# A modulation vector moved from TensorE's narrow products to GpSimd and ScalarE

### What does this kernel compute?

```python
x = first_block(x, ...)            # two layers: attention, then _swiglu
mod = jax.nn.silu(c) @ w_ada + b_ada          # c: (1, 1024), w_ada: (1024, 6144)
sh1, sc1, g1, sh2, sc2, g2 = jnp.split(mod[:, None, :], 6, axis=-1)
h = rms_norm(x, norm_mix_g) * (1.0 + sc1) + sh1
...
def _swiglu(h, w_gate, w_up, w_down):
    return (jax.nn.silu(h @ w_gate) * (h @ w_up)) @ w_down
```

### What was edited?

The modulation's weights arrive transposed: a tile holds 128 outputs on the partitions and the 1024 inputs along the row. The condition comes as 128 equal rows. GpSimd multiplies a tile with these rows in place, ScalarE copies the product in place with a sum along the row into one column of `adac`, and no narrow product is left on TensorE. The condition's silu, on 128 x 1024 in place of 128 x 8, moves from the start to just before the first feed-forward layer. ScalarE's loops in parts 0 and 1 take two hidden tiles per turn.

```diff
 # SyncE
-                eng.dma_start(araw[s][:, :, :], src).then_inc(ada_land[s], 16)
+                eng.dma_start(araw[s][:, :], src).then_inc(ada_land[s], 16)
...
+                if which == 0:
+                    eng.dma_start(cs[:, :], c_row).then_inc(in_c, 16)
 # ScalarE
+            def sum_ada(j, s):
+                eng.wait_ge(ada_times, j + 1)
+                eng.activation(araw[s][:, :], araw[s][:, :], ACT.Copy, accum_out=col(adac, j)).then_inc(ada_sum, 1)
...
+                    if which < 2 and part < 2:
+                        with eng.Fori(0, nt // 2) as w:
+                            for s in range(2):
+                                unit(2 * w + s)
+                                sum_ada(2 * w + j + s, s)
...
                     if part < len(PARTS) - 1:
-                        with eng.Fori(u, u + KD // 2) as v:
-                            split_hi(v + 1, 0)
-                            split_hi(v + 1, 1)
+                        with eng.Fori(0, KD // 2) as w:
+                            for s in range(2):
+                                split_hi(w + u + 1, s)
+                                if which < 2 and part == 0:
+                                    sum_ada(2 * w + j + s, s)
...
-            eng.activation(cs[:, :], vec[:, V_C:V_C + KD], ACT.Silu).then_inc(cs_ready, 1)
...
+            eng.wait_ge(in_c, 16)
+            eng.activation(cs[:, :], cs[:, :], ACT.Silu).then_inc(cs_ready, 1)
             ffn(0, yh, lambda u: residual(u, Q_MID, V_MIX1, V_KV))
 # GpSimd
-            def fold_ada(j, s):
+            def times_ada(j, s):
                 eng.wait_ge(ada_land[s], 8 * (j + 2 - s))
-                wait(eng, ada_sum, j)
-                eng.tensor_tensor(aprod[:, :, :], araw[s][:, :, :], cs[:, :].unsqueeze(2).to_broadcast([P, KD, P]),
-                                  ALU.mult).then_inc(ada_fold, 1)
-                for m, half in enumerate((4, 2)):
-                    eng.wait_ge(ada_fold, 3 * j + m + 1)
-                    eng.tensor_tensor(aprod[:, 0:half, :], aprod[:, 0:half, :], aprod[:, half:2 * half, :],
-                                      ALU.add).then_inc(ada_fold, 1)
-                eng.wait_ge(ada_fold, 3 * j + 3)
-                wait(eng, ada_mm, j - 1)
-                eng.tensor_tensor(asum[s][:, :], aprod[:, 0, :], aprod[:, 1, :], ALU.add).then_inc(ada_sum, 1)
+                eng.tensor_tensor(araw[s][:, :], araw[s][:, :], cs[:, :], ALU.mult).then_inc(ada_times, 1)
 # TensorE
-            def modulation(j, s):
-                eng.wait_ge(ada_sum, j + 1)
-                eng.matmul(col(M, j), asum[s][:, :], ones[:, 0:1], start=True, stop=True).then_inc(ada_mm, 1)
```

More of the change, by code:

```diff
@@ L131, in loop, with build_program @@
         body(i)
-def build_program(nc, x_t, const_d, vec_d, stream, ada_w, out_t):
+def build_program(nc, x_t, const_d, vec_d, stream, ada_w, c_row, out_t):
     with ExitStack() as ctx:
@@ L156, in build_program @@
         modc = sb("modc", [P, 48])
-        cs = sb("cs", [P, KD])
+        cs = sb("cs", [P, D])
+        adac = sb("adac", [P, 2 * ADA_TILES])
         small = sb("small", [P, 32])
@@ L180, in build_program @@
             gs, us, si, af = [sb(n, [P, SEQ], F32, r) for n in ("gs", "us", "si", "af")]
-            araw = [sb(f"araw{s}", [P, KD, P], F32, r) for s in range(2)]
-            aprod = sb("aprod", [P, KD, P], F32, r)
-            asum = [sb(f"asum{s}", [P, P], F32, r) for s in range(2)]
+            araw = [sb(f"araw{s}", [P, D], F32, r) for s in range(2)]
         PADC = CONF_K - 1
@@ L194, in build_program @@
         O = ctx.enter_context(nc.psum_tensor("O", [P, SEQ], F32))
-        M = Z[BANKS - 1]
         in_vec, in_con = sem("in_vec"), sem("in_con")
@@ L233, in build_program @@
         ada_land = [sem("ada_land0"), sem("ada_land1")]
-        ada_fold, ada_sum, ada_mm = sem("ada_fold"), sem("ada_sum"), sem("ada_mm")
+        in_c = sem("in_c")
+        ada_times, ada_sum = sem("ada_times"), sem("ada_sum")
         modc_ready, gmc_ready, y_ready = sem("modc_ready"), sem("gmc_ready"), sem("y_ready")
@@ L289, in load_ada @@
                 wait(eng, ada_sum, j - 1)
-                src = ada_w[j] if isinstance(j, int) else ada_w[bass.ds(j, 1)].rearrange("a p k c -> (a p) k c")
-                eng.dma_start(araw[s][:, :, :], src).then_inc(ada_land[s], 16)
+                src = ada_w[j] if isinstance(j, int) else ada_w[bass.ds(j, 1)].rearrange("a p c -> (a p) c")
+                eng.dma_start(araw[s][:, :], src).then_inc(ada_land[s], 16)
             at = 1
@@ L481, in ffn, with unit @@
                 for part, nt in enumerate(PARTS):
-                    with eng.Fori(u, u + nt) as v:
-                        n = v - u
+                    def unit(n):
+                        v = n + u
                         split_hi(v + 1, 0)
@@ L498, in ffn @@
                             eng.activation(tile(hid, n), csb[:, :], ACT.Copy).then_inc(a_hi, 1)
-                    u, f = u + nt, f + nt
-                    if part < len(PARTS) - 1:
-                        with eng.Fori(u, u + KD // 2) as v:
-                            split_hi(v + 1, 0)
-                            split_hi(v + 1, 1)
+                    j = ADA_TILES * which + (PARTS[0] + KD) * part
+                    if which < 2 and part < 2:
[3 more added lines that the diff above has]
+                                sum_ada(2 * w + j + s, s)
+                    else:
+                        with eng.Fori(0, nt) as n:
+                            unit(n)
+                    u, f, j = u + nt, f + nt, j + nt
+                    if part < len(PARTS) - 1:
+                        with eng.Fori(0, KD // 2) as w:
[3 more added lines that the diff above has]
+                                    sum_ada(2 * w + j + s, s)
                     else:
@@ L912, in _ @@
             eng.tensor_tensor(gfe[:, :], vec[:, V_FIN:V_FIN + KD], vec[:, V_FIN:V_FIN + KD], ALU.mult).then_inc(gfe_sum, 1)
-            eng.wait_ge(ada_mm, half)
-            eng.tensor_tensor(modc[:, 0:half], M[:, 0:half], vec[:, V_ADA:V_ADA + half], ALU.add).then_inc(modc_ready, 1)
+            eng.wait_ge(ada_sum, half)
+            eng.tensor_tensor(modc[:, 0:half], adac[:, 0:half], vec[:, V_ADA:V_ADA + half], ALU.add).then_inc(modc_ready, 1)
             eng.wait_ge(gfe_sum, 4)
@@ L926, in last_of_first @@
             def last_of_first(u):
-                eng.wait_ge(ada_mm, 2 * half)
-                eng.tensor_tensor(modc[:, half:2 * half], M[:, half:2 * half], vec[:, V_ADA + half:V_ADA + 2 * half],
+                eng.wait_ge(ada_sum, 2 * half)
+                eng.tensor_tensor(modc[:, half:2 * half], adac[:, half:2 * half], vec[:, V_ADA + half:V_ADA + 2 * half],
                                   ALU.add).then_inc(modc_ready, 1)
@@ L1200, in with_ada @@
                             for s in range(2):
-                                fold_ada(2 * w + j + s, s)
+                                times_ada(2 * w + j + s, s)
                                 hidden(2 * w + f + s, part)
@@ L1209, in ffn @@
                             for s in range(2):
-                                fold_ada(2 * w + (j + nt) + s, s)
+                                times_ada(2 * w + (j + nt) + s, s)
                 add_round(rnd, second=which == 1, but_last=which > 0)
@@ L1446, in slot @@
                         spread_root(S_MID)
-                        project(10, 17)
-                        eng.wait_ge(modc_ready, 1)
-                        project(17, 24)
+                        project(10, 24)
                 slot(0, 0, attn=False)
@@ L1465, in ffn @@
                 for part, nt in enumerate(PARTS):
-                    j = ADA_TILES * which + (PARTS[0] + KD) * part - 2
                     if part == 0 and stat_idx is not None:
@@ L1478, in ffn @@
                         steps(u + 1, nt - 1, src_h, src_l, ready, x_before)
[L1479 to L1484, removed]
+                    if which < 2 and part == 0:
+                        steps(u + 2, nt - 2, src_h, src_l, ready, x_before)
                     elif part > 0:
@@ L1487, in ffn @@
                     u += nt
[L1488 to L1495, removed]
+                    steps(u, KD // 2, hid_h, hid_l, a_lo, f, nt)
                     u, f = u + KD // 2, f + nt
@@ L1597 @@
         "stream": stream,
-        "ada_w": tiles(a["w_ada_2"][0]),
+        "ada_w": np.asarray(a["w_ada_2"][0]).T.reshape(2 * ADA_TILES, P, D),
+        "c_row": np.repeat(a["c_2"], P, axis=0),
     }
```

### What does the profiler show before the change?

How to read it: one execution, slowest core, us unless ns; L and a number is a source line. 1 busy time by engine, 2 the same in 40 slices (tenths; PEclk the granted TensorE clock), 3 DMA queues, 4 the chain that set the end, 5 groups by cost and what they waited for, 6 DMA issues and landing times.

```text
span 2123.2 us, 29409 instructions
## 1 busy us (share of the span) xinstructions
PE 2047.5 (96%) x9460; PEld 1655.3 (78%) x9460; DVE 1119.8 (53%) x1418; ACT 810.6 (38%) x1090; POOL 760.0 (36%) x559
## 2 busy tenths in 40 slices
PE   7999999999998999999999999999999989999997
PEld 5777788888886777788888877888887777888886
DVE  6666544454365666444453445799955442332323
ACT  5444444222253445454222255422226245422224
POOL 3111167862134333277871144444442021101012
PEclk9999999999999999999999999999999999999999
DMA  4212233533333334244543232322322222333333
GB/s 139 70 59 69 79 129 130 192 133 108 99 109 79 90 79 90 86 138 143 168 148 99 92 116 69 98 91 98 92 96 79 89 79 89 96 93 98 99 97 100
DMA packets 62733, 218.21 MB, mean 103 GB/s; under 512 B 7648, under 2 KB 7776, under 8 KB 62560
## 3 DMA queue, kind: packets, MB, share of 16 engines
q1 hardware_dynamic: 59616, 213.43, 31.6%
q0 software_dynamic: 3072, 4.20, 1.5%
HBM read 211.31 MB, written 2.10 MB: 101 GB/s over the span
## 4 chain that ended last, share of the span: by engine, by line
PE 85%; POOL 4%; issue 4%; DVE 3%; ACT 2%; DMA 1%; POOLq 0%; SPq 0%; DVEq 0%; ACTq 0%
PE G L1274 27%; PE G L1276 26%; PE G L1275 26%; POOL qkv L1141 2%; PE Z L1364 1%; PE Z L1383 1%; PE O L1401 1%; DVE wl L636 1%; ACT wh L336 1%; DMA raw<-stream 1%; DVE sp L740 0%; POOL kl L1131 0%; DMA qkv<-tmp 0%; POOL ql L1131 0%; POOL ssum L1083 0%
## 5 line engine op out<-in xcount | busy, mean ns | idle before, releaser
L336 ACT ACTIVATE wh<-raw 128x1024 fp32r<-128x1024 f32 x348 | 368.8, 1060 | 982.7 <-PE G L1276 917.9
L1274 PE MATMUL G<-xh,wh 128*128 128x512 f32 x1648 | 657.1, 399 | 29.1 <-DVE wl L636 10.5
L1275 PE MATMUL G<-xl,wh 128*128 128x512 f32 x1648 | 646.0, 392 | 0.0
L1276 PE MATMUL G<-xh,wl 128*128 128x512 f32 x1648 | 645.7, 392 | 0.0
L636 DVE TENSOR_TENSOR wl<-raw,wh 128x1024 fp32r<-128x1024 f32 x292 | 440.9, 1510 | 240.5 <-ACT wh L336 237.0
L1274 PEld LDWEIGHTS G<-xh,wh 128*128 128x128 f32 x1648 | 312.3, 189 | 109.7 <-DVE wl L636 24.9
L1274 PE MATMUL G<-yh,wh 128*128 128x512 f32 x960 | 379.2, 395 | 16.5 <-DVE wl L636 10.5
L1275 PE MATMUL G<-yl,wh 128*128 128x512 f32 x960 | 375.6, 391 | 0.0
L1276 PE MATMUL G<-yh,wl 128*128 128x512 f32 x960 | 375.2, 391 | 0.0
L1276 PEld LDWEIGHTS G<-xh,wl 128*128 128x128 f32 x1648 | 311.8, 189 | 66.6
L1275 PEld LDWEIGHTS G<-xl,wh 128*128 128x128 f32 x1648 | 312.5, 190 | 62.5 <-issue 0.7
(11 more groups left out here) (170 smaller groups left out, 1783.6 us busy)
## 6 DMA issues: line engine op xcount, KB each, us to landing
raw<-stream SPq DMA_DIRECT2D x348, 512.0 KB, 3.5
araw<-ada_w SPq DMA_DIRECT2D x48, 512.0 KB, 4.2
qkv<-tmp POOLq DMA_DIRECT2D x64, 64.0 KB, 4.0
h<-x_t SPq DMA_DIRECT2D x8, 256.0 KB, 7.0
out_t<-h SPq DMA_DIRECT2D x8, 256.0 KB, 2.4
con<-const_d SPq DMA_DIRECT2D x1, 1344.0 KB, 10.2
vec<-vec_d SPq DMA_DIRECT2D x1, 212.0 KB, 3.4
```

The lines of the kernel that those rows point to most:

```text
L336: eng.activation(wh[s][:, :, :], raw[s][:, :, :], ACT.Copy).then_inc(w_hi, 1)
L1274: eng.matmul(G[s][:, :], wh[s][:, k, :], src_h[:, k, :], start=k == 0, stop=False)
L1275: eng.matmul(G[s][:, :], wh[s][:, k, :], src_l[:, k, :], start=False, stop=False)
L1276: mm = eng.matmul(G[s][:, :], wl[s][:, k, :], src_h[:, k, :], start=False, stop=k == kt - 1)
```

### How long did it take before?

| what | before |
|---|---|
| time, median of 3 runs (lowest to highest) | 2126.28 us (2120.81 to 2128.6) |
| the profiled execution's own time | 2125.46 us |
| its span in the profile | 2123.2 us |
| TensorE matmul busy | 2047.5 us (96%) |
| VectorE busy | 1119.8 us (53%) |
| ScalarE busy | 810.6 us (38%) |
| GpSimd busy | 760.0 us (36%) |
| chain that ended last: TensorE's share | 85% |
| mean granted TensorE clock, share of full speed | 0.987 |

### What was expected?

TensorE was taken to bound the feed-forward stages; a ring in the first part's down product would lose 28 us, against 7 us gained from narrow products: net about 20 us slower, 2146 us, range 2133 to 2155.

### Did it help?

Run time went up by 0.82%.

The changed kernel takes 2141.7 us (median of 5 runs, 2138.45 to 2146.68), against 2126.28 before: the medians lie 15.4 us apart. The ratio over all runs is 1.0082, 95% interval 1.0064 to 1.01, so the change made the kernel slower. The forecast was 2146 us, slower, with a range of 2133 to 2155.

What follows compares the result with a forecast made beforehand.

Steps and rivals of the forecast that it cites:

- The narrow products cost 0.22 us each on the path: Feed-forward stages: each of 48 narrow products on TensorE costs about 0.22 us, all 10.5 us, which the change removes.
- The 32 outside the down product: Narrow products outside the first part's down product: removing them gains 7 us; the 16 inside are already in the 2.1.
- The down product becomes a ring: First part's down product, two layers: sum, modulation load, weight tile's issue, split and next sum wait on each other.
- A turn takes 7.8 us: Ring in the down product: 0.77 to issue, 4.5 to split, 1.06 split, 1.15 sum, 0.19 accumulator read, small gaps.
- Six to seven turns in each layer lose 2.1 us each, 28 us in all: First part's down product: turns of 7.8 us where TensorE wants 5.7; about 14 us lost per layer.
- Net 20 us slower: Whole kernel: 28 us lost in the down products against 7 us gained from 32 narrow products, about 20 us slower.
- GpSimd and ScalarE have time to spare beside gate and up: Beside gate and up: GpSimd and ScalarE's short sums have time to spare; no size given.
- The strongest way to the other side, loads that land far enough ahead: Down product: if weight tiles landed early enough, the ring never closes, only the narrow products' 10.5 us show: 2116 us.
- TensorE as the limit of the down product before (5.7 us a turn): First part's down product: TensorE wants a product every 5.5 us, or 5.7 with the narrow product.

### Why was the prediction right, and which sizes were off?

The main cause of the 15.4 us is a ring of waits in the down product of part 0, in each of the first two layers. One queue issues the weight tiles and the modulation tiles in turn, and a modulation load waits there for the sum that frees its buffer. The change put this sum on ScalarE behind the split of a weight tile. So the split of one tile, the sum, the queue's wait, the load of the next tile and its split follow one another with no overlap. A turn measured 7.62 us in layer one and 7.38 in layer two, where TensorE's product needs 5.44, and the stage grew from 52.0 to 63.9 us in layer one and from 52.0 to 62.2 in layer two, 22.05 together.

That this is the cause was shown from both ends. With the sum put ahead of the split in ScalarE's order the kernel took 2116.8 us. With ScalarE's order kept and only the modulation load issued one weight tile later it took 2113.95 us. Each keeps all the work of the change, and each is faster than the kernel before it was timed with (2124.75 and 2127.1 us). An extra copy of 1.04 us between split and sum, 16 times, made 2153.8 us; the same copy beside gate and up, 32 times, left 2142.0 us. So ScalarE's work costs time inside the ring and none that these runs can see outside it.

Point by point:

- *The narrow products cost 0.22 us each on the path.* Right: 0.246 us measured beside gate and up, and 8.0 us in all when they alone were left out of the kernel before. The 32 outside the down product were counted with 7 us; without the 0.7 us that each down product gave in that run, 6.6 us remain for them.
- *The down product becomes a ring.* Right in every link: split, sum, modulation load, weight load, next split stand in this order in the trace.
- *A turn takes 7.8 us.* Measured 7.62 and 7.38. The sum was guessed at 1.15 us and takes 1.04, with the next instruction starting 0.1 us before the recorded end of the one ahead.
- *Six to seven turns in each layer lose 2.1 us each, 28 us in all.* This is the term that was sized too large: with the measured turns, six of them lose 7.62 - 5.7 = 1.9 us each in layer one and 1.7 in layer two, 11.5 and 10.1 us, and the trace has 11.9 and 10.2. That is 22 us in place of 28.
- *Net 20 us slower.* With 22 us lost and about 7 gained the sum is 15, and the medians differ by 15.4. The time lies 4 us under the forecast and within its range.
- *GpSimd and ScalarE have time to spare beside gate and up.* Right: 32 extra copies there on ScalarE changed nothing, and GpSimd was busy for 33.5 of 76 us in part 1.

The strongest way to the other side, loads that land far enough ahead, would have given 2116 us by the forecast. The two kernels in which the ring is open took 2116.8 and 2113.95 us: the change's idea was worth its price, and the order of two waits cost it. The second lies lower than the narrow products alone explain. The prediction took TensorE as the limit of the down product before (5.7 us a turn), but loads held it up there too: without the narrow products it still took 51.3 us per layer, and 49.06 with the modulation load one tile later.

### What carries over to other kernels?

When work moves to another engine, ask what its completion releases, and which instructions it now stands behind in that engine's order. A wait in a shared load queue holds back every load behind it, also those that have nothing to do with it; if the awaited work in turn stands behind a user of those loads, the two form a ring. Here spare time did not hide it: ScalarE was idle for 5 to 6 us of each turn of 7.6. Either link could be cut without changing the work: let the releasing operation go first, or issue the waiting load one turn later.

### What did the runs show of the hardware that was not expected?

GpSimd's multiplication of 128 x 1024 takes 2.40 us with the condition as full rows, written in place; before, written to another tile and with the condition as eight numbers per partition repeated over 128 columns, it took 1.90 us, for the same number of results. The Trainium skill, "GPSIMD Engine Reference", section 2.1, says that the two read streams take turns at one read port, with a floor of about 2.5 cycles per element for two inputs. At the clock that its section 1 gives (1.2 GHz), that would be an estimated 2.13 us for 1024 elements; the full rows' 2.40 us lie above it, while the repeated operand's 1.90 us lie below it, so the floor as stated does not hold for an operand that repeats. No run here separates the repeating from the writing in place.

VectorE's rest of a weight tile, `wl`, takes 1.23 us in layer one's down product after the change and between 1.23 and 2.31 us there before, beside GpSimd's folds. In the timeline after, at the end of gate and up of part 0, one meets a GpSimd operation:

```profile
359.60 1.29 POOL L1196 TENSOR_TENSOR af<-si,us 128x512 f32<-128x512 f32 x1 [4.90 <-DVE us L851]
359.93 2.05 DVE L654 TENSOR_TENSOR wl<-raw,wh 128x1024 fp32r<-128x1024 f32 x1 [0.40 <-ACT wh L336]
```

The two overlap for 0.96 us, and `wl` takes 0.82 us longer than its 1.23. The Trainium skill, "SBUF — State Buffer", section "Who interferes with whom", says that a VectorE instruction with two SBUF inputs contends with a GpSimd instruction that reads SBUF, and calls such contention an exclusive lock; the row agrees with a lock to 0.14 us. No run here turned this into time: `wl` lies outside the ring.

TensorE's granted clock fell inside the ring. Over the down product of part 0 in layer one it averaged 1.00 of full speed in the four kernels where this stage took 49 to 52 us, 0.97 after the change, 0.95 with the extra copy beside gate and up, and 0.93 with it in the ring. After the change TensorE had to wait six times there, and behind the fifth such wait its matmuls followed each other at 0.43 us in place of 0.23, the lower of its two levels (1.2 of 2.4 GHz), until 405.24:

```profile
401.49 0.60 PE L1283 MATMUL G<-yh,wh 128*128 128x512 f32 x1 [2.36 <-DVE wl L654]
401.88 0.63 PE L1284 MATMUL G<-yl,wh 128*128 128x512 f32 x1
402.31 0.63 PE L1285 MATMUL G<-yh,wl 128*128 128x512 f32 x1
```

It was not what set the turn: the next split, at 406.38, waited for a load all the same, 7.26 us after the one ahead.
